# Loads requested a block ahead and rows scaled before their transposes in a decoder layer

### What is the reference?

```python
h = rmsnorm(x, pre_norm_mix) * (1 + sc1) + sh1       # sh1 ... g2 from silu(c) @ w_ada + b_ada
z = h @ w_in                                         # 1024 -> 2208 columns
cq, ckv, kpe, rq, rk, rv, rg = jnp.split(z, offsets, axis=-1)
# mla_group
q = (rmsnorm(cq) @ w_q_b).reshape(B, S, 8, 96)       # 64 plain + 32 rotated columns a head
kv = (rmsnorm(ckv) @ w_kv_b).reshape(B, S, 8, 128)   # 64 for keys, 64 for values
k = concatenate([k_nope, broadcast(rope(kpe))])
y_mla = rmsnorm(softmax(causal(q @ k.T * scale)) @ v)
# retention_group, chunks of 128 tokens
o = inner + cross                                    # decayed scores @ v, and q @ state
y_ret = silu(rg) * groupnorm(o) * gn_gain
x = x + g1 * rmsnorm(concatenate([y_mla, y_ret]) @ w_out)
h = rmsnorm(x) * (1 + sc2) + sh2
f = (silu(h @ w_gate) * (h @ w_up)) @ w_down         # 1024 -> 2816 -> 1024
x = x + g2 * rmsnorm(f)
```

### What does the change do?

- The piece `yt` is split: `yg` scales the retention rows (VectorE), `yt` transposes them. In a block's fill the query pieces and `yst`, `yg`, `yt` are interleaved (`woven`).
- SyncE requests the query latents of block si + 2 when block si begins, and the rope tables of the next block when the rows of this one have been moved. A residual store and the next `x` load (`out_moves`) are issued three items after their `fin`.
- In stage A the group norm and gate of a retention chunk come one or two slots later on ScalarE, VectorE and GpSimd; the rotated keys are made a slot later, behind the norm of the latents; the modulation products (`ada`) and their loads move from blocks 0 to 3 to blocks 1 to 4.
- In stage C the down products sit in banks 4, 5 first and 6, 7 second, and wait for each hidden tile rather than for all 22.
- In the fill of the first block six of the `wo` pieces move ahead of the query pieces.

```diff
@@ stage_a
-        if sb < 4:
-            at[10].append(("ada", 2 * sb))
-            at[19].append(("ada", 2 * sb + 1))
+        if 0 < sb < 5:
+            at[10].append(("ada", 2 * sb - 2))
+            at[19].append(("ada", 2 * sb - 1))
@@ out_pieces
-    lst = [("yst", si), ("yt", si, 0), ("yt", si, 1)]
+    lst = [("yst", si), ("yg", si, 0), ("yg", si, 1), ("yt", si, 0), ("yt", si, 1)]
...
+            if hf == 0 and j + 2 < 4:
+                lst.append(("yg", si, j + 2))
             if hf == 1 and j + 2 < 4:
                 lst.append(("yt", si, j + 2))
...
+def woven(si):
+
+    q = q_pieces(si + 1)
+    o = out_pieces(si - 1)
+    return q[:2] + o[:1] + q[2:4] + o[1:2] + q[4:5] + o[2:3] + q[5:6] + o[3:4] + q[6:7] + o[4:5] + q[7:] + o[5:]
@@ stage_b
-            fill += q_pieces(1) + [("wo", i) for i in range(16)]
+            fill += [("wo", i) for i in range(6)] + q_pieces(1) + [("wo", i) for i in range(6, 16)]
         else:
-            fill = (q_pieces(si + 1) if si < 7 else []) + rest + out_pieces(si - 1)
-            rest = []
+            fill = woven(si) if si < 7 else out_pieces(6)
@@ step_banks
-            P.sit(("d", st[1], st[2], st[3]), ((6, 7), (4, 5))[st[2] % 2], "d")
+            P.sit(("d", st[1], st[2], st[3]), ((4, 5), (6, 7))[st[2] % 2], "d")
@@ pe_program, down product
-            pe.wait_ge(S.dve_took, "up", si, NJ - 1)
...
+                    pe.wait_ge(S.dve_took, "up", si, g_ * 4 + q)
@@ act_program, stage A
-        if sb > 0 and i in (7, 11, 15, 19):
-            normal(sb - 1, (i - 7) // 4)
+        if sb > 0 and i in (9, 13, 17):
+            normal(sb - 1, (i - 9) // 4)
+        if sb > 1 and i == 1:
+            normal(sb - 2, 3)
@@ dve_program, stage A (kp1 and kp2 of the rotated keys move from z_first to z_second)
-        if sb > 0 and i in (7, 11, 15, 19):
-            gain_shift(4 * (sb - 1) + (i - 7) // 4)
+        if sb > 0 and i in (8, 12, 16):
+            gain_shift(4 * (sb - 1) + (i - 8) // 4)
+        if sb > 1 and i == 0:
+            gain_shift(4 * (sb - 2) + 3)
...
@@ dve_program, piece
-        elif k == "yt":
+        elif k == "yg":
             si, j = p[1:]
             n = 4 * si + j
             v.wait_ge(S.pool_did, "sv", si)
...
             ts(m.ygb[n % 2], m.yg[n % 2], m.sv[si % 2][:, j:j + 1], ALU.mult).then_inc(*S.dve_did.tick("ygb", n))
+        elif k == "yt":
+            si, j = p[1:]
+            n = 4 * si + j
             v.wait_ge(S.made, *p)
@@ pool_program, z_part, gi == 1: moved to rope_part, called one slot later
-            g.wait_ge(S.dve_did, "kp", sb, j)
-            if n >= 6:
-                g.wait_ge(S.made, "cqb", (n - 6) // 4)
-            tt(m.kpn[n % 6], m.kp1[n % 2], m.kp2[n % 2], ALU.add).then_inc(*S.pool_did.tick("kpn", sb, j))
@@ pool_program, stage A
-        if sb > 0 and i in (8, 12, 16):
-            gated(4 * (sb - 1) + (i - 8) // 4)
-        if sb > 1 and i == 0:
-            gated(4 * (sb - 2) + 3)
-        z_part(sb, j, gi)
+        if late:
+            rope_part(*late.pop())
+        z_part(sb, j, gi)
+        if gi == 1:
+            late.append((sb, j))
+        if sb > 0 and i in (10, 14, 18):
+            gated(4 * (sb - 1) + (i - 10) // 4)
+        if sb > 1 and i == 2:
+            gated(4 * (sb - 2) + 3)
@@ sp_program, stage B
-        if first and 0 < si < 7:
-            tables(si + 1)
-        if first and 1 <= si < 7:
-            latent_load(si + 1)
+        if first and si < 6:
+            latent_load(si + 2)
+        while moves and moves[0][0] <= k:
+            out_moves(q, S, P, moves.pop(0)[1], x1_store, xt3_load)
...
             elif p[0] == "qr" and p[3] == 1:
                 q_rows(p[1], p[2])
+                if p[2] == 1 and p[1] < 7:
+                    tables(p[1] + 1)
...
             elif p[0] == "fin":
-                out_moves(q, S, P, p, x1_store, xt3_load)
-            elif p[0] == "yt":
+                moves.append((k + 3, p))
+            elif p[0] == "yg":
                 n = 4 * p[1] + p[2]
                 if n + 2 < 32:
                     yg_load(n + 2)
```

More of the change, by code:

```diff
@@ L243, in stage_a @@
     return slots
-COST = {"k": 0.44, "qr": 0.66, "qn": 0.66, "yst": 0.1, "yt": 0.46, "op": 0.44, "fin": 0.1, "rk": 0.46, "rq": 0.46, "ck": 0.46, "cqa": 0.46,
+COST = {"k": 0.44, "qr": 0.66, "qn": 0.66, "yst": 0.1, "yt": 0.46, "yg": 0.2, "op": 0.44, "fin": 0.1, "rk": 0.46, "rq": 0.46, "ck": 0.46, "cqa": 0.46,
         "cqb": 0.46, "v": 0.44, "s": 0.3, "u": 0.24, "o": 0.46, "wo": 0.3, "h2": 0.46}
@@ L364, in step_banks @@
         else:
-            P.sit(("d", st[1], st[2], st[3]), ((6, 7), (4, 5))[st[2] % 2], "d")
+            P.sit(("d", st[1], st[2], st[3]), ((4, 5), (6, 7))[st[2] % 2], "d")
 def fill_bank(P, p, banks, ring):
-    if p[0] in ("yst", "fin", "wo", "x2"):
+    if p[0] in ("yst", "yg", "fin", "wo", "x2"):
         return
@@ L1049, in act_program @@
     z_second(*late.pop())
+    normal(6, 3)
     for p in P.bridge:
@@ L1178, in z_first @@
         n = 4 * sb + j
[L1179 to L1190, removed]
+        if g == 2:
             v.wait_ge(S.made, "z", sb, j, 2)
@@ L1213, in z_second @@
             b = P.seat[("z", sb, j, 1)][0]
+            v.wait_ge(S.act_did, "zq", sb, j, 1)
+            if n == 0:
+                v.wait_ge(S.act_did, "sint")
+            if n >= 2:
+                v.wait_ge(S.pool_did, "kpn", (n - 2) // 4, (n - 2) % 4)
+            zk = ps[b][:, 256:288]
+            tt(m.kp1[n % 2].rearrange("p (a f) -> p a f", a=2), zk.rearrange("p (a f) -> p a f", a=2),
+               bcast(m.Ct[:, n * 48 + 32:n * 48 + 33], [[0, 2], [1, 16]]), ALU.mult)
+            tt(m.kp2[n % 2].rearrange("p (a f) -> p a f", a=2), bass.AP(zk.tensor, zk.offset + 16, [list(zk.ap[0]), [-16, 2], [1, 16]]),
+               m.St[:, n * 96 + 64:n * 96 + 96].rearrange("p (a f) -> p a f", a=2), ALU.mult).then_inc(*S.dve_did.tick("kp", sb, j))
             v.wait_ge(S.pool_did, "lst", sb, j)
@@ L1478, in dve_program @@
     z_second(*late.pop())
+    gain_shift(27)
     for p in P.bridge:
@@ L1572, in z_part, with rope_part @@
             tt(m.rqk[n % 6], m.r1[n % 2], m.r2[n % 2], ALU.add).then_inc(*S.pool_did.tick("rqk", sb, j))
+    def rope_part(sb, j):
+        n = 4 * sb + j
+        g.wait_ge(S.dve_did, "kp", sb, j)
+        if n >= 6:
+            g.wait_ge(S.made, "cqb", (n - 6) // 4)
+        tt(m.kpn[n % 6], m.kp1[n % 2], m.kp2[n % 2], ALU.add).then_inc(*S.pool_did.tick("kpn", sb, j))
     def state(n):
@@ L1691, in pool_program @@
     ada_load(0)
+    late = []
     for sb, i, j, gi, pieces in P.slots:
@@ L1961, in sp_program @@
             x_load(4 * sb + 7 + i // 3)
-        if sb == 3 and i == 11:
+        if sb == 4 and i == 11:
             q.wait_ge(S.pool_did, "g2", 0)
             load(dr["g2"][:, 0:512], m.gp).then_inc(*S.s_g2.land(6))
-        if sb in (2, 3) and i in (0, 11):
-            gain_loads(2 * sb + (i > 0))
-        if sb == 4 and i == 2:
+        if sb in (3, 4) and i in (0, 11):
+            gain_loads(2 * sb - 2 + (i > 0))
+        if sb == 5 and i == 2:
             q.wait_ge(S.pool_did, "g2", 1)
@@ L1983, in sp_program @@
                 load(bass.AP(dr["tab"].tensor, (k * NSB * 128 + hd * 32 + hf * 16) * 512, [[128 * 512, NSB], [512, 16], [1, 512]]), t_).then_inc(*S.s_tab.land(0))
[L1984 to L1987, removed]
+        if sb > 0 and i in (12, 16):
+            yg_store(4 * (sb - 1) + (i - 12) // 4)
+        if sb > 1 and i in (0, 4):
+            yg_store(4 * (sb - 2) + 2 + i // 4)
         if sb == 7:
@@ L1998, in sp_program @@
                     q_rows(0, p[2])
+    yg_store(26)
     yg_store(27)
@@ L2010, in sp_program @@
     done = []
+    moves = []
     for k, (si, units, now) in enumerate(P.items):
@@ L2053, in sp_program @@
             load(m.x6[j % 2], dr["x1"][(ORDER[0] * 4 + j) * 128:(ORDER[0] * 4 + j + 1) * 128, :]).then_inc(*S.l_xg[j % 2].land(j))
+    for k, p in moves:
+        out_moves(q, S, P, p, x1_store, xt3_load)
     for i_, st in enumerate(P.steps):
```

### What did one profiled run look like?

One profiled execution on the slowest core, in us unless ns is written; L12 is line 12 of the kernel. 1 busy time (PEld: TensorE's weight loads), 2 busy tenths in 40 slices (PEclk: granted clock), 3 DMA queues, 4 the chain that ended last, 5 costly groups with the idle time before them and its releaser, 6 DMA issues.

```text
span 2330.5 us, 37759 instructions; the slowest of 8 cores (2307.4 to 2330.5 us)
## 1 busy us (share of the span) xinstructions
PE 1940.1 (83%) x13536; PEld 1000.9 (43%) x13536; DVE 850.3 (36%) x1787; ACT 921.1 (40%) x1381; POOL 619.4 (27%) x941
## 2 busy tenths in 40 slices
PE   1788987768869787867767769999999999999998
PEld 1354444435435454534434424444444444444443
DVE  6366665456222233433445542221313131313111
ACT  3254554338759786756434201221212121212111
POOL 2255554412312213223234421202020202020202
PEclk9899999889979898979767879999999999999999
DMA  9777431230220423142222835311121212111101
GB/s 253 126 173 152 124 93 48 78 73 11 82 71 20 100 67 92 57 103 88 69 99 90 149 98 130 109 37 73 37 73 37 73 37 73 37 68 42 64 10 55
DMA packets 90429, 190.41 MB, mean 82 GB/s; under 512 B 7816, under 2 KB 38152, under 8 KB 90248
## 3 DMA queue, kind: packets, MB, share of 16 engines
q1 hardware_dynamic: 61336, 157.80, 21.3%
q0 software_dynamic: 28912, 30.21, 8.7%
HBM read 164.98 MB, written 51.12 MB: 93 GB/s over the span
## 4 chain that ended last, share of the span: by engine, by line
PE 63%; DVE 9%; DMA 8%; ACT 6%; issue 6%; POOL 5%; SPq 2%; DVEq 0%; POOLq 0%; ACTq 0%
PE bank L615 33%; PE bank L896 13%; PE bank L829 7%; ACT PT L909 4%; PE bank L757 4%; PE bank L858 4%; DMA xt<-x 2%; PE bank L621 2%; SPq L1821 2%; DMA wadab<-w_ada 2%; DMA cqT<-cqT_scr 1%; POOL xt L1538 1%; POOL gs L1538 1%; DVE mo L1130 1%; ACT yn L909 1%
## 5 line engine op out<-in xcount | busy, mean ns | idle before, releaser
L909 ACT ACTIVATE PT<-bank 128x1024 bf16<-128x1024 f32 x528 | 513.6, 1024 | 269.7 <-PE bank L829 261.0
L829 PE MATMUL bank<-Q,KT 96*128 96x512 bf16 (+3 forms) x1152 | 339.0, 385 | 21.2 <-ACT PT L909 14.5
L615 PE MATMUL bank<-h2T,Wu 128*128 128x512 bf16 x1408 | 333.8, 380 | 9.0 <-DVE tf L1127 9.0
L615 PE MATMUL bank<-h2T,Wg 128*128 128x512 bf16 x1408 | 338.1, 384 | 1.4 <-DVE h2T L1124 1.4
L909 ACT ACTIVATE sgt<-bank 128x512 bf16<-128x512 f32 x176 | 105.3, 598 | 549.7 <-PE bank L615 549.7
L896 PE MATMUL bank<-Wd,h1T 128*128 128x512 bf16 x1408 | 305.2, 379 | 7.7 <-DVE h1T L1119 7.7
L615 PE MATMUL bank<-W,hT 128*128 128x512 bf16 (+2 forms) x1280 | 273.8, 364 | 31.5 <-ACT cqn L909 29.6
L1119 DVE TENSOR_TENSOR h1T<-bank,sgt 128x512 bf16<-128x512 f32 x176 | 121.7, 692 | 433.0 <-PE bank L615 428.3
L858 PEld LDWEIGHTS bank<-V,PT 128*128 128x128 bf16 x4224 | 209.2, 101 | 139.8 <-issue 46.8
L858 PE MATMUL bank<-V,PT 128*128 128x65 bf16 x4224 | 226.5, 198 | 11.5 <-POOL PT L1538 9.3
L615 PEld LDWEIGHTS bank<-h2T,Wu 128*128 128x128 bf16 x1408 | 137.7, 98 | 178.0 <-issue 14.5
(11 more groups left out here) (169 smaller groups left out, 1849.4 us busy)
## 6 DMA issues: line engine op xcount, KB each, us to landing
xt<-x SPq DMA_DIRECT2D x64, 512.0 KB, 5.4
xf<-x_scr SPq DMA_DIRECT2D x60, 512.0 KB, 3.3
x_scr<-xt SPq DMA_DIRECT2D x32, 512.0 KB, 2.9
out<-xf SPq DMA_DIRECT2D x32, 512.0 KB, 2.7
waf<-w_ada SPq DMA_DIRECT2D x4, 2048.0 KB, 20.2
wadab<-w_ada POOLq DMA_DIRECT2D x8, 1024.0 KB, 16.2
yg_scr<-yn SPq DMA_DIRECT2D x32, 256.0 KB, 3.0
yg<-yg_scr SPq DMA_DIRECT2D x32, 256.0 KB, 2.5
```

What stands on the lines that cost most here:

```text
L615: x = pe.e.matmul(out, lhsT=l, rhs=r, start=i == 0, stop=i == len(lst) - 1)
L829: x = pe.e.matmul(ps[2 * (k % 2) + b][:, o:o + 512 - c0], lhsT=m.KT[t][0:96, h * 512 + (kb % 4) * 128:h * 512 + (kb % 4 + 1) * 128], rhs=m ...
L909: return a.e.activation(out=out, in_=in_, func=func, **kw)
```

### How long did it take before?

| what | before |
|---|---|
| time, median of three runs | 2329.7 us (2325.27 to 2550.05) |
| profiled execution: its own time | 2332.13 us |
| profiled execution: span of the slowest core, core 3 | 2330.5 us |
| spans of the eight cores | 2307.4 to 2330.5 us |
| TensorE matmul busy | 1940.1 us, 83% |
| ScalarE busy | 921.1 us, 40% |
| VectorE busy | 850.3 us, 36% |
| GpSimd busy | 619.4 us, 27% |
| mean granted clock of TensorE, core 3 | 0.926 |

### What was predicted before the run?

TensorE standing still in its instruction order was taken to bound all three stages. Terms of 75, 40, 12, 22 and 10 us made 159, less 24 given back, net 135, so 2195 us, between 2130 and 2275.

### Faster or slower?

The edit saved 8.0% of the run time.

The changed kernel takes 2138.85 us (median of four runs, 2135.41 to 2148.27) against 2329.7 us before. The ratio is 0.9196 with a 95% interval from 0.9144 to 0.9248, so about 187 us are gone; some runs of the kernel before were disturbed, and the ratios here and the 187 us leave those out.

The account below looks back on a forecast made before the run.

Parts of the forecast that it names:

- The latent load sat in SyncE's queue behind the last residual stores.: Attention stage: query latents asked for a block earlier should land long before use, taking back 75 of 87.5 us.
- The rows, 40 us in the attention stage and 12 after it: Waits for scaled retention rows: 40 of 63.4 us taken back in attention, 12 of 26.8 us after 1300 us.
- The chain of statistics and scale at a block's start: Attention stage: statistics and scale before the row scaling still form a chain, so only 40 of 63.4 us was taken.
- 24 us given back: Loss of 24 us: residual stores three items later with x reloads behind them, and large blocks bound by the exponentials.
- the way in which the kernel was to end slower: Short blocks: postponed stores and x reloads hold three output buffers and TensorE, about 2345 us; slower by over 2%, chance 0.04.
- Stage A, 22 us for modulation loads and latent norm: Later modulation load and shorter route to the latent norm attack waits of 12.5 + 29.6 us; 22 taken.
- The banks and waits of the down products, 10 us: Exchanged down banks and finer waits attack waits of 9.0 + 7.7 us; 10 taken.

### Why was the prediction right, and which of its terms were mis-sized?

The forecast was 2195 us, faster by about 135; measured are 2138.85 us, faster by about 187 and near the lower end of the range, 2130 to 2275. The direction and the mechanism held: TensorE stood still in its instruction order for things that had been asked for, or computed, too late, and the exponentials were not close enough to being the limit to keep the time: ScalarE was busy for 66% of the attention stage before and for 79% after.

The main cause is the two waits of the attention stage, and each is worth its time by itself. TensorE stood 87.5 us for the query latents and 63.4 us for the scaled retention rows there. With only the loads of query latents and rope tables asked for earlier the first wait was gone and the kernel took 0.9723 of before, the attention stage 62.9 us less. With only the retention rows scaled earlier the second nearly went and it took 0.9736, that stage 52.8 us less. Their sum, 115.7 us, is nearly the 123.8 us that the attention stage lost in the whole change. The forecast fell short by some 53 us of the 187.8 between the mean spans of the cores: 24 for a price that was not paid, 8 in the attention stage that neither cure gave alone, 17 in the input stage, 8 for the rows and 7 for the down products, less 12 for the loads.

- **"The latent load sat in SyncE's queue behind the last residual stores."** Right. The load landed 5.4 us after it was issued, yet TensorE stood 12.7 us for it, because it went out as the fifth request behind a store that waited for the block before. When the load was put back to the start of its block in the changed kernel, 49.0 us of this wait returned and the time rose to 2173.46 us. The tile had two buffers all along: the Trainium skill, page "Trainium Kernel Development and Optimization", section "Best Practices", advises double buffers so that DMA overlaps with compute. Here the two buffers did not bring that overlap, with 87.5 us of waits, as long as the request stood behind a wait. The term was somewhat too large, 75 us for 62.9.
- **The rows, 40 us in the attention stage and 12 after it.** Too small in the first and too large in the second: alone they gave 52.8 and 7.4 us. The chain of statistics and scale at a block's start, for which a third was held back, was hidden better than that: the wait in the attention stage went from 63.4 to about 7 us. That the query pieces, which now stand between its steps, hide it is argued and was not run alone. The stretches of the span in which the two waits were read, 63.4 and 26.8 us, overlap by 10 us; over the whole span the wait was 87.5 us, so 2.7 us were counted twice.
- **"24 us given back" for postponed stores and x reloads, and for large blocks bound by the exponentials.** This is the step that failed. With the stores issued at once the kernel took 2139.41 us, the same as with them delayed, so the delay costs nothing, and with it falls the way in which the kernel was to end slower, through stores and reloads that come too late because they are postponed. TensorE's wait for ScalarE's exponentials rose only from 14.5 to 19.6 us. Something was given back, but elsewhere: TensorE's wait for GpSimd's causal mask rose from 9.3 to 48.2 us. It rises with either of the two cures (27.4 us with the early loads alone, 20.8 with the early rows alone), stays with the stores at once (43.5) and fell to 21.5 when the latent loads were put back late. In 17.0 of the 48.2 us the mask stood behind GpSimd's residual sum, which waited for an `x` reload issued behind a residual store. So a reload did hold TensorE in the short blocks, but through GpSimd's order and with or without the postponement: with the stores at once the three waits were still 5.0, 4.2 and 5.2 us. Another order was not run.
- **No term for the clock.** A wait also costs time behind it. In the kernel before the granted clock fell to 0.50 in such a stand of 12.7 us, and the next 5 us of full work still ran at 0.70. With dead matmuls in the latent waits, and those waits ended by the same load as before, the clock stayed at 1.00 at that border and the attention stage fell by 10.1 us. In the whole change the mean granted clock of the stage rose from 0.88 to between 0.94 and 0.95 over the eight cores, and its matmuls took 560.5 us instead of 584.1. Most of this came with the rows, 565.1 us when they alone were scaled earlier, and little with the loads, 588.8 us alone, or 576.9 against 581.6 on the four cores with the higher clock. The Trainium skill, page "TensorE: Matmul & The Clock Gate", section "HAM oscillation — how this bites in real kernels", describes this pattern, a wait for a load after which the next piece of compute starts cold; the trace of the kernel before agrees, 45 matmuls in the first 5 us of full work against 60 with the dead work.
- **Stage A, 22 us for modulation loads and latent norm.** Too small, 39.3 measured. Putting the modulation products back into the first four blocks gave back 16.0 us of it; the remaining 23.3 us are put down to the shifted group norm and rotated keys, which were not run alone. The wait for the latent norm shows only 6 us less, but 14.7 us of waits for the transposed input, which the forecast had no term for, went with them.
- **The banks and waits of the down products, 10 us.** Both waits, 9.0 and 7.7 us, are gone from the page; of the 24.7 us that the feed-forward stage lost, 7.4 came with the rows alone, so about 17 are left for them. They were not run alone.

### What carries over to other kernels?

When a short load ends a long wait, look at what stands ahead of it in the issuing engine's order before thinking of bandwidth: a request that depends on nothing should not be placed behind one that waits for another block's tail. Two waits at the same border can be independent; run each cure alone on the old kernel and add. A wait of TensorE can cost its length and then a slow restart (here 12.7 us, then 5 us at a clock of 0.70), and what stands next in another engine's order (here the mask behind the residual sum) takes some of the gain: count all three.
